# Second attention: the probabilities scaled by their inverse row sums on ScalarE, one step later, in place of VectorE

## The chip, the core and the metric

The kernel runs on one core of one Trainium2 chip. The time is device microseconds (us) of one execution. The core's engines run their own instruction streams in order and meet only through semaphores: TensorE (PE in the profile; PEld is its weight load), VectorE (DVE), ScalarE (ACT), GpSimd (POOL) and SyncE (SP, which issues DMAs here).

## The reference, cut to what matters

Two layers of a decoder trunk on 512 positions of width 1024: a forgetting attention, a gated MLP, then a second attention (MLA, with a low-rank latent and a rotary part) and another MLP. The change lies in the second attention. For each of 16 heads and each block of 128 queries it computes

```
s = einsum('bqhd,bkhd->bhqk', qn, k_nope) + einsum('bqhr,bkr->bhqk', qr, k_rope)
p = masked_softmax(s * scale, causal_mask(start, S))      # exp(s - max) / row sum
o = einsum('bhqk,bkhd->bqhd', p, v)
```

A head has four query blocks. With the causal mask, block b of a head needs (b + 1) x 128 keys, so its probabilities are a 128x128, 128x256, 128x384 or 128x512 tile. There are 64 such units in the second attention.

## The kernel before, in words

All matrices are held in pairs of a rounded part and a rest (`gh` and `gl`, `hh` and `hl`, `wh` and `wl`), and each product is three matmuls. Weights come by DMA into `raw`, ScalarE copies them to `wh` (`split`, L520) and VectorE subtracts to get `wl` (L824).

The second attention is a software pipeline written out by hand: `mla_step(t, s, ...)` exists once for TensorE, ScalarE and VectorE, with t a pair of heads and s from 0 to 7 the unit within the pair (four units a head; b is s mod 4). Within a step every engine also does its part of the next head's projections (`fill`). In step s:

- TensorE runs a few projection matmuls (L1232), the scores of unit s (L1361, mask L1368), then transposes the normalised probabilities of unit s-2 (`turn`, L1381), which wait for the semaphore `pn` and for a free transpose bank (`tr_lo`). At b = 2 it also multiplies the finished head by its values (`weighted`, L1399).
- VectorE takes the row maximum of unit s (L950), then `normalise` of unit s-1: the reciprocal of the row sums (L958) and the multiplication of the probabilities in place (L960, which raises `pn`). Then it takes the rest of the transposed unit s-2 (`turned`, L965). At b = 1 follow a weight split (L824) and the rotary product (L1151); at b = 2 the rest of q (L1156), a weight split (L824) and the rest of k (L1163); at b = 3 the rest of v (L1183) and of the head's output (L971).
- ScalarE copies the transposed unit s-2 (`turned`, L604), then takes the exponential of unit s with the row maximum as a per-partition bias and the row sums as an accumulated output (`exp`, L597; the profile shows the accumulator's read as a second entry). At b = 1 follow a weight split (L520) and a copy of q (L751); at b = 2 the copy of v (L783), of q (L757), a weight split (L520) and two copies of k and v (L761, L762); at b = 3 the head's output (L611).

The order on each engine is the order of this code. While the first half of the stage runs, GpSimd computes the modulation of the last MLP from weights that it fetches itself (`ada_buf`, `ada_acc`); it reads and writes SBUF only. The probabilities are in four buffers in turn: three parts of `tmp`, and `diag` for the 512 wide ones.

Of the kernel before, what the change touches and what calls it, by code (L numbers as in the profile page):

```python
# [11 lines left out]
ACT = mybir.ActivationFunctionType  # L12
# [3 lines left out]
P = 128  # L16
# [3 lines left out]
QB = S // P  # L20
# [43 lines left out]
U_FOX, U_MLA = 0, HEADS * QB  # L64
# [50 lines left out]
def build(nc, x, c, ada_w, ada_b, fox_w_in, fox_b_f, fox_w_o, mla_w_a, mla_g_q, mla_g_kv,  # L115
# [7 lines left out]
    with ExitStack() as ctx:  # L123
        def sb(name, shape, dt):
            return ctx.enter_context(nc.sbuf_tensor(name, shape, dt))

        def sem(name):
            return ctx.enter_context(nc.semaphore(name))
# [37 lines left out]
        rsum = sb("rsum", [P, 8], F32)  # L166
        rinv = sb("rinv", [P, 8], F32)
# [31 lines left out]
        def v_half(g, j):  # L199
            return v_all(g).rearrange("p (k d) -> p k d", d=P)[:, :, j * HD:(j + 1) * HD]  # L200

        def tr_half(bk):
            return TR[bk][:, 0:QB * HD].rearrange("p (k d) -> p k d", d=HD)
# [6 lines left out]
        def tr_at(u):  # L210

            return u if u == 0 else u + 1
# [10 lines left out]
        prob = [tmp[:, 0, :], tmp[:, 1, :], tmp[:, 5, :], diag[:, :]]  # L223
# [11 lines left out]
        def first(i):  # L235
            return isinstance(i, int) and i == 0

        def turned_unit(i, s):

            return None if first(i) and s < 2 else s - 2  # L240

        def done_head(i, s):

            return None if first(i) and s < QB else s // QB - 1
# [52 lines left out]
        expd = sem("expd")  # L297
        rinv_s = sem("rinv_s")
        pn = sem("pn")
# [212 lines left out]
        def _(act):  # L512
# [78 lines left out]
            def exp(u, unit):  # L591

                nc_ = (u % QB + 1) * P
                act.wait_ge(nmax_s, unit + 1)


                act.activation(prob[u % 4][:, 0:nc_], SC[u % 2][:, 0:nc_], ACT.Exp,  # L597
                               bias=nmax[:, u % 8:u % 8 + 1], accum_out=rsum[:, u % 8:u % 8 + 1]
                               ).then_inc(expd, 1)

            def turned(h, b, r, bk):

                act.wait_ge(tr_r, r + 1)
                act.activation(pt_view(gh, h, b), TR[bk][:, 0:(b + 1) * P].rearrange("p (k q) -> p k q", q=P),  # L604
                               ACT.Copy).then_inc(tr_hi, 1)

            def o_take(h, t, hd):

                act.wait_ge(pv, hd + 1)
                rows = slice(h * HD, (h + 1) * HD)  # L610
                act.activation(tile(gh, t)[rows, :], OV[h][rows, :], ACT.Copy).then_inc(o_hi, 1)  # L611
# [28 lines left out]
            def split_after(n0, i, per, nxt):  # L640

                act.wait_ge(mm, i * per + (n0 + 1))
                if nxt is None:
                    split(n0 + 2, i, per)
                else:
                    split(nxt + n0 + 2)
# [102 lines left out]
            def mla_nope(n_q):  # L749
                act.wait_ge(mm, n_q + 1)  # L750
                act.activation(mq[0:HD, :], PJ[T_MLA % 2][0:HD, :], ACT.Copy).then_inc(nope, 1)  # L751

            def mla_take(h, par):

                act.wait_ge(nope, h + 1)
                act.wait_ge(rot, h + 1)
                act.activation(q_tile(gh, par), mq, ACT.Copy, scale=MLA_SCALE).then_inc(ev_a, 1)  # L757

            def mla_take_kv(par, n_kv):
                act.wait_ge(mm, n_kv + 1)  # L760
                act.activation(k_tile(gh, par)[0:HD, :], PJ[(T_MLA + 1) % 2][0:HD, :], ACT.Copy).then_inc(k_hi, 1)  # L761
                act.activation(vT[0:HD, :], PJ[(T_MLA + 1) % 2][HD:P, :], ACT.Copy).then_inc(ev_a, 1)  # L762
# [4 lines left out]
            split_after(C_MLA + 1, 0, 0, 0)  # L767
            mla_take_kv(0, C_MLA + 1)

            def mla_step(t, s, fill, nxt):  # L770

                j, b = s // QB, s % QB
                R = t * (2 * MLA_TR) + R_MLA
                n0 = C_MLA + 2 * (j + 1)
                v = turned_unit(t, s)
                if v is not None and v < 8:
                    r = MLA_TR * (v // QB) + tr_at(v % QB)
                    turned(v // QB % 2, v % QB, R + r, (R_MLA + r) % 2)
                if s < 8:
                    exp(s, t * 8 + (U_MLA + s))  # L780
                if s < 8 and b == 2:
                    act.wait_ge(tr_r, R + (MLA_TR * j + 2))
                    act.activation(v_half(gh, j), tr_half((R_MLA + MLA_TR * j + 1) % 2), ACT.Copy  # L783
                                   ).then_inc(tr_hi, 1)
                h = done_head(t, s)
                if b == 3 and h is not None:
                    o_take(h % 2, t + h // 2, t * 2 + (H_MLA + h))
                if fill and b == 1:
                    split_after(n0, t, 4, nxt)
                    mla_nope(t * 4 + n0)  # L790
                if fill and b == 2:
                    mla_take(t * 2 + (j + 1), 1 - j)
                    split_after(n0 + 1, t, 4, nxt)
                    mla_take_kv(1 - j, t * 4 + (n0 + 1))
# [21 lines left out]
        def _(dve):  # L816
            def f32(ap):
                return ap.bitcast(F32)
# [8 lines left out]
            def split_after(n0, i, per, nxt):  # L827
                if nxt is None:
                    split(n0 + 2, i, per)
                elif nxt + n0 + 2 < C_END:  # L830
                    split(nxt + n0 + 2)
# [115 lines left out]
            def maximum(u, unit):  # L947
                nc_ = (u % QB + 1) * P
                dve.wait_ge(score, unit + 1)
                dve.tensor_reduce(nmax[:, u % 8:u % 8 + 1], SC[u % 2][:, 0:nc_], AX.X, ALU.max, negate=True  # L950
                                  ).then_inc(nmax_s, 1)

            def normalise(u, unit):

                nc_ = (u % QB + 1) * P
                c = slice(u % 8, u % 8 + 1)
                dve.wait_ge(expd, unit + 1)
                dve.reciprocal(rinv[:, c], rsum[:, c]).then_inc(rinv_s, 1)  # L958
                dve.wait_ge(rinv_s, unit + 1)
                dve.tensor_scalar(prob[u % 4][:, 0:nc_], prob[u % 4][:, 0:nc_], rinv[:, c], None,  # L960
                                  ALU.mult).then_inc(pn, 1)

            def turned(h, b, r, bk):
                dve.wait_ge(tr_hi, r + 1)
                dve.tensor_tensor(pt_view(gl, h, b), TR[bk][:, 0:(b + 1) * P].rearrange("p (k q) -> p k q", q=P),  # L965
                                  f32(pt_view(gh, h, b)), ALU.subtract).then_inc(tr_lo, 1)

            def o_take(h, t, hd):
                dve.wait_ge(o_hi, hd + 1)
                rows = slice(h * HD, (h + 1) * HD)  # L970
                dve.tensor_tensor(tile(gl, t)[rows, :], OV[h][rows, :], f32(tile(gh, t)[rows, :]), ALU.subtract  # L971
                                  ).then_inc(o_lo, 1)
# [199 lines left out]
            def mla_step(t, s, fill, nxt):  # L1172
                j, b = s // QB, s % QB
                R = t * (2 * MLA_TR) + R_MLA
                n0 = C_MLA + 2 * (j + 1)
                t0 = t * 4 + (T_MLA + 2 * (j + 1))
                if s < 8:
                    maximum(s, t * 8 + (U_MLA + s))
                if s <= 8 and (s or not first(t)):
                    normalise(s - 1, t * 8 + (U_MLA + s - 1))  # L1180
                if s < 8 and b == 3:
                    dve.wait_ge(tr_hi, R + (MLA_TR * j + 2))
                    dve.tensor_tensor(v_half(gl, j), tr_half((R_MLA + MLA_TR * j + 1) % 2),  # L1183
                                      f32(v_half(gh, j)), ALU.subtract).then_inc(tr_lo, 1)
                v = turned_unit(t, s)
                if v is not None and v < 8:
                    r = MLA_TR * (v // QB) + tr_at(v % QB)
                    turned(v // QB % 2, v % QB, R + r, (R_MLA + r) % 2)
                h = done_head(t, s)
                if b == 3 and h is not None:  # L1190
                    o_take(h % 2, t + h // 2, t * 2 + (H_MLA + h))
                if fill and b == 1:
                    split_after(n0, t, 4, nxt)
                    mla_rotate(t * 2 + (j + 1), t * 4 + n0)
                if fill and b == 2:
                    mla_take(1 - j, t0)
                    split_after(n0 + 1, t, 4, nxt)
                    mla_take_kv(t * 2 + (j + 1), 1 - j, t0 + 1)
# [425 lines left out]
```

## Time and profile before

| | us |
|---|---|
| median of 3 runs | 1536.11 (1535.33 to 1536.22) |
| the profiled execution's own time | 1533.59 |
| its span, first to last instruction | 1531.9 |
| PE busy in the span | 1380.0 (90%) |
| DVE busy | 942.4 (62%) |
| ACT busy | 596.8 (39%) |
| POOL busy | 456.4 (30%) |

The busy shares are means over the whole program. The second attention is a stage of about 200 us in it, near 884 to 1087 us of the span, and what the change is worth has to be read there. A busy PE is counted with pipelined matmuls, so 90% is not 90% of its peak.

### The profile page before, as it was taken

The numbers are of one execution on the slowest core, as the hardware profiler recorded it, in microseconds if no ns is written. First come the engines' busy times: TensorE is split into PE (matmuls) and PEld (weight loads), VectorE is DVE, ScalarE is ACT, GpSimd is POOL, SyncE is SP. The second block draws the span as 40 slices with busy tenths as digits, with TensorE's granted clock in tenths as the row PEclk, the third lists the DMA queues.
The fourth block names the chain that finished last, engine by engine and source line by source line (L and its number), as shares of the span: only waits on it lengthen the run. The fifth ranks groups of instructions, "written<-read, shape, count | busy, mean of one in ns | idle before, by whom it ended". The sixth has DMA issues, their size and how long they took to land.

```text
span 1531.9 us, 20845 instructions
## 1 busy us (share of the span) xinstructions
PE 1380.0 (90%) x6287; PEld 1086.3 (71%) x6303; DVE 942.4 (62%) x1398; ACT 596.8 (39%) x1051; POOL 456.4 (30%) x452
## 2 busy tenths in 40 slices
PE   6699999979699999999987587788979999999997
PEld 2567777758478788888865466666867888888885
DVE  2648778544677876653337679878446767675323
ACT  4434444432344334332223255566334444432222
POOL 2058887005888820000008888400000000000000
PEclk8799999987799999999978789999889999999998
DMA  9434443103456533323333333212122333333331
GB/s 335 155 95 114 127 118 110 56 15 107 119 152 168 158 101 97 99 88 101 90 85 95 89 98 98 51 31 55 40 82 69 96 96 96 96 96 92 97 101 67
DMA packets 228312, 154.50 MB, mean 101 GB/s; under 512 B 29597, under 2 KB 216946, under 8 KB 227250
## 3 DMA queue, kind: packets, MB, share of 16 engines
q1 hardware_dynamic: 217522, 116.26, 26.1%
q0 software_dynamic: 10752, 37.75, 8.6%
q8 instruction: 22, 0.36, 0.1%
q14 instruction: 16, 0.13, 0.0%
HBM read 151.89 MB, written 2.10 MB: 101 GB/s over the span
## 4 chain that ended last, share of the span: by engine, by line
PE 72%; DVE 13%; issue 7%; ACT 5%; SPq 1%; DMA 1%; ACTq 0%; DVEq 0%
PE pj L1232 60%; PE ov L1399 2%; PE sc L1361 2%; DVE nmax L950 2%; ACT wh L520 2%; PE tr L1381 2%; PE sc L1280 2%; DVE wl L824 2%; DVE hl L860 1%; DVE tmp L866 1%; DMA first_ada<-in_ada_w_dram 1%; DVE diag L960 1%; PE ov L1274 1%; DVE tmp L1151 1%; DVE diag L849 1%
## 5 line engine op out<-in xcount | busy, mean ns | idle before, releaser
L824 DVE TENSOR_TENSOR wl<-raw,wh 128x1024 fp32r<-128x1024 f32 (+2 forms) x215 | 267.4, 1244 | 325.0 <-ACT wh L520 324.0
L1232 PE MATMUL pj<-hh,wh 128*128 128x512 f32 x1000 | 410.2, 410 | 58.5 <-DVE gl L1156 9.6
L520 ACT ACTIVATE wh<-raw 128x1024 fp32r<-128x1024 f32 (+2 forms) x215 | 205.4, 956 | 505.2 <-PE pj L1232 503.1
L1232 PE MATMUL pj<-hh,wl 128*128 128x512 f32 x1000 | 397.4, 397 | 0.0
L1232 PE MATMUL pj<-hl,wh 128*128 128x512 f32 x1000 | 397.4, 397 | 0.0
L1232 PEld LDWEIGHTS pj<-hh,wh 128*128 128x128 f32 x1000 | 192.0, 192 | 118.7 <-issue 36.7
L1232 PEld LDWEIGHTS pj<-hh,wl 128*128 128x128 f32 x1000 | 192.3, 192 | 41.9
L456 POOL DMA_DIRECT2D ada_buf<-in_ada_w_dram x96 | 76.3, 794 | 483.9 <-PE sc L1280 345.1
L1232 PEld LDWEIGHTS pj<-hl,wh 128*128 128x128 f32 x1000 | 193.2, 193 | 35.7 <-issue 0.2
L1232 PE MATMUL pj<-gh,wh 128*128 128x512 f32 x512 | 204.5, 399 | 3.3 <-DVE gl L971 2.3
L1232 PE MATMUL pj<-gh,wl 128*128 128x512 f32 x512 | 202.5, 396 | 0.0
L1232 PE MATMUL pj<-gl,wh 128*128 128x512 f32 x512 | 202.3, 395 | 0.0
L483 POOL TENSOR_TENSOR ada_buf<-ada_buf,csil 128x768 f32<-128x768 f32 x96 | 143.6, 1496 | 10.4 <-DMA ada_buf<-in_ada_w_dram 7.4
L485 POOL TENSOR_TENSOR ada_buf<-ada_buf 128x384 f32<-128x384 f32 x96 | 120.1, 1251 | 7.5
L1232 PEld LDWEIGHTS pj<-gh,wh 128*128 128x128 f32 x512 | 98.3, 192 | 24.0 <-DVE gl L971 2.7
L1232 PEld LDWEIGHTS pj<-gh,wl 128*128 128x128 f32 x512 | 97.8, 191 | 20.5
L1232 PEld LDWEIGHTS pj<-gl,wh 128*128 128x128 f32 x512 | 97.8, 191 | 19.3
L604 ACT ACTIVATE gh<-tr 128x128 fp32r<-128x128 f32 (+3 forms) x128 | 55.9, 437 | 128.6 <-PE tr L1381 127.0
L950 DVE TENSOR_REDUCE nmax<-sc 128x1 f32<-128x128 f32 (+3 forms) x128 | 61.9, 484 | 62.3 <-PE sc L1368 61.3
L1053 DVE SCALAR_TENSOR_TENSOR tmp<-pj,conv,tmp 128x510 f32<-128x510 f32 x88 | 65.9, 748 | 11.9 <-DVE tmp L1050 1.5
L597 ACT ACTIVATE tmp<-sc,nmax 128x128 f32<-128x128 f32 (+2 forms) x96 | 45.4, 473 | 65.5 <-DVE nmax L950 65.5
L692 ACT ACTIVATE tmp<-pj,conv 128x512 f32<-128x512 f32 x88 | 67.2, 763 | 0.0
(166 smaller groups left out, 1708.8 us busy)
## 6 DMA issues: line engine op xcount, KB each, us to landing
raw<-in_ffn_w_in_dram SPq DMA_DIRECT2D x88, 512.0 KB, 3.8
ada_buf<-in_ada_w_dram POOLq DMA_DIRECT2D x96, 384.0 KB, 3.9
raw<-in_ffn_w_out_dram SPq DMA_DIRECT2D x32, 448.0 KB, 3.3
raw<-in_fox_w_in_dram SPq DMA_DIRECT2D x24, 512.0 KB, 3.9
first_ada<-in_ada_w_dram SPq DMA_DIRECT2D x8, 1024.0 KB, 10.1
raw<-in_ffn_w_out_dram SPq DMA_DIRECT2D x16, 512.0 KB, 3.5
first_ada<-in_ada_w_dram SPq DMA_DIRECT2D x1, 4096.0 KB, 24.7
raw<-in_fox_w_o_dram SPq DMA_DIRECT2D x8, 512.0 KB, 3.5
```

The costliest lines, as they stand in the source:

```text
L456: pool.dma_start(ada_buf[:, half, :, :], src).then_inc(ada_in[half], 16)
L483: pool.tensor_tensor(buf, buf, coef.to_broadcast([P, AK, AG]), ALU.mult).then_inc(ada_step, 1)
L485: pool.tensor_tensor(buf[:, 0:2, :], buf[:, 0:2, :], buf[:, 2:4, :], ALU.add).then_inc(ada_step, 1)
L520: act.activation(wh[:, n0 % 2, 0:kt, :], raw[:, n0 % 2, 0:kt, :], ACT.Copy).then_inc(w_hi, 1)
L597: act.activation(prob[u % 4][:, 0:nc_], SC[u % 2][:, 0:nc_], ACT.Exp, bias=nmax[:, u % 8:u % 8 + 1], accum_out=rsum[:, u % 8:u % 8 + 1]).t ...
L604: act.activation(pt_view(gh, h, b), TR[bk][:, 0:(b + 1) * P].rearrange("p (k q) -> p k q", q=P), ACT.Copy).then_inc(tr_hi, 1)
L692: act.activation(y, PJ[(T + j) % 2][:, :], ACT.Identity, bias=ccol(l, 3, f), scale=ccol(l, 2, f)).then_inc(ev_a, 1)
L824: dve.tensor_tensor(wl[:, n0 % 2, 0:kt, :], raw[:, n0 % 2, 0:kt, :], f32(wh[:, n0 % 2, 0:kt, :]), ALU.subtract).then_inc(w_lo, 1)
L950: dve.tensor_reduce(nmax[:, u % 8:u % 8 + 1], SC[u % 2][:, 0:nc_], AX.X, ALU.max, negate=True).then_inc(nmax_s, 1)
L1053: dve.scalar_tensor_tensor(out=y[:, 2:S], in0=bk[:, 0:S - 2], scalar=ccol(l, 0, f), in1=y[:, 2:S], op0=ALU.mult, op1=ALU.add).then_inc(ev_ ...
L1232: ins = pe.matmul(bank_[:, :], (wl if term == 2 else wh)[:, s, kt, :], (rl if term == 1 else rh)(kt), start=start and j == 0, stop=stop an ...
L1280: ins = pe.matmul(SC[0][:, t:t + 1], ada_acc[:, t * P:(t + 1) * P], ones[:, 0:1], start=True, stop=True)
```

## The change

In the second attention, VectorE's step keeps the reciprocal (`inverse`) and no longer multiplies. ScalarE gets a new function, `scaled`, which multiplies the probabilities of unit s-1 in place by their inverse row sums, given to the activation as a per-partition scale, and raises `pn`. It stands in ScalarE's step s right behind the exponential of unit s. The first attention keeps `normalise` on VectorE.

```
+            def scaled(u, unit):
+                nc_ = (u % QB + 1) * P
+                act.wait_ge(rinv_s, unit + 1)
+                act.activation(prob[u % 4][:, 0:nc_], prob[u % 4][:, 0:nc_], ACT.Copy,
+                               scale=rinv[:, u % 8:u % 8 + 1]).then_inc(pn, 1)
...
                 if s < 8:
                     exp(s, t * 8 + (U_MLA + s))
+                if s <= 8 and (s or not first(t)):
+                    scaled(s - 1, t * 8 + (U_MLA + s - 1))
...
+            def inverse(u, unit):
+                c = slice(u % 8, u % 8 + 1)
+                dve.wait_ge(expd, unit + 1)
+                dve.reciprocal(rinv[:, c], rsum[:, c]).then_inc(rinv_s, 1)
...
                 if s <= 8 and (s or not first(t)):
-                    normalise(s - 1, t * 8 + (U_MLA + s - 1))
+                    inverse(s - 1, t * 8 + (U_MLA + s - 1))
```

Below stands what an engine's stream holds in the loop over head pairs, before and after. The numbers are those of each kernel's own lines: L774 is `scaled`, and L792 of the changed kernel is L783 of the one before. First ScalarE, from the exponential of the 384 wide unit (b = 2) to the copies of the next head's k and v, before:

```order
L597 ACTIVATE tmp,rsum<-sc,nmax 128x384
L782 REGISTER_ALU
L783 ACTIVATE gh<-tr 128x4x64
L755 ISA
L757 ACTIVATE gh<-tmp 128x512
L642 REGISTER_ALU
L517 ISA
L520 ACTIVATE wh<-raw 128x256
L761 ACTIVATE gh<-pj 64x512
L762 ACTIVATE tmp<-pj 64x512
```

The same place on ScalarE after the change:

```order
L597 ACTIVATE tmp,rsum<-sc,nmax 128x384
L774 ACTIVATE tmp<-tmp,rinv 128x256
L791 REGISTER_ALU
L792 ACTIVATE gh<-tr 128x4x64
L755 ISA
L757 ACTIVATE gh<-tmp 128x512
L642 REGISTER_ALU
L517 ISA
L520 ACTIVATE wh<-raw 128x256
L761 ACTIVATE gh<-pj 64x512
L762 ACTIVATE tmp<-pj 64x512
```

One activation, the scaling of the 256 wide unit, has come in between the exponential and five copies.

Then ScalarE from the exponential of the 512 wide unit (b = 3) into the next head's first two units, before:

```order
L597 ACTIVATE diag,rsum<-sc,nmax 128x512
L609 REGISTER_ALU
L611 ISA
L611 ACTIVATE gh<-ov 64x512
L603 REGISTER_ALU
L604 ACTIVATE gh<-tr 128x3x128
L594 REGISTER_ALU
L597 ACTIVATE tmp,rsum<-sc,nmax 128x128
L603 REGISTER_ALU
L604 ACTIVATE gh<-tr 128x4x128
```

and after:

```order
L597 ACTIVATE diag,rsum<-sc,nmax 128x512
L774 ACTIVATE tmp<-tmp,rinv 128x384
L609 REGISTER_ALU
L611 ISA
L611 ACTIVATE gh<-ov 64x512
L603 REGISTER_ALU
L604 ACTIVATE gh<-tr 128x3x128
L594 REGISTER_ALU
L597 ACTIVATE tmp,rsum<-sc,nmax 128x128
L774 ACTIVATE diag<-diag,rinv 128x512
L603 REGISTER_ALU
L604 ACTIVATE gh<-tr 128x4x128
```

The scaling of the 384 wide unit now stands ahead of the copy of the head's output (L611), and that of the 512 wide unit behind the exponential of the next head's first unit.

VectorE at b = 3, from the row maximum to the copy of v's rest, before:

```order
L950 TENSOR_REDUCE nmax<-sc 128x1
L958 RECIPROCAL rinv<-rsum 128x1
L960 TENSOR_SCALAR tmp<-tmp,rinv 128x384
L1182 REGISTER_ALU
L1183 TENSOR_TENSOR gl<-tr,gh 128x4x64
```

and after (L959 is the row maximum, L966 the reciprocal, L1197 the rest of v):

```order
L959 TENSOR_REDUCE nmax<-sc 128x1
L966 RECIPROCAL rinv<-rsum 128x1
L1196 REGISTER_ALU
L1197 TENSOR_TENSOR gl<-tr,gh 128x4x64
```

The multiplication is gone from VectorE; nothing else on it has moved. TensorE's, GpSimd's and SyncE's streams hold the same instructions in the same order.

## Rows read from the trace of the kernel before

**Rows 1.** Windows, all engines: busy us (x count), granted clock, DMA share, GB/s.
```profile
core 0: us, PE busy (x) PEld busy (x) DVE busy (x) ACT busy (x) POOL busy (x), PEclk, DMA share, GB/s
892.86:977.23 84.37, 65.70 (x348) 51.43 (x346) 74.99 (x139) 45.01 (x120) 68.55 (x71) 0.95 0.35 94
977.23:1058.88 81.65, 70.28 (x399) 55.78 (x399) 65.70 (x162) 53.17 (x141) 0.00 (x0) 1.00 0.15 34
```

**Rows 2.** Timeline, line L1183, once a head: start us, duration us.
```profile
892.86 0.42 DVE L1183 TENSOR_TENSOR gl<-tr,gh 128x256 fp32r<-128x256 f32 x1
...
977.23 0.42 DVE L1183 TENSOR_TENSOR gl<-tr,gh 128x256 fp32r<-128x256 f32 x1
...
1072.15 0.41 DVE L1183 TENSOR_TENSOR gl<-tr,gh 128x256 fp32r<-128x256 f32 x1
1083.05 0.42 DVE L1183 TENSOR_TENSOR gl<-tr,gh 128x256 fp32r<-128x256 f32 x1
```

**Rows 3.** Timeline, ScalarE, one head; in brackets idle before, and its releaser.
```profile
1007.63 0.58 ACT L597 ACTIVATE tmp<-sc,nmax 128x384 f32<-128x384 f32 x1 [1.31 <-DVE nmax L950]
...
1008.21 0.38 ACT L783 ACTIVATE gh<-tr 128x256 fp32r<-128x256 f32 x1
1008.47 0.63 ACT L757 ACTIVATE gh<-tmp 128x512 fp32r<-128x512 f32 x1
...
1009.90 0.59 ACT L762 ACTIVATE tmp<-pj 64x512 f32<-64x512 f32 x1
...
1011.93 0.69 ACT L597 ACTIVATE diag<-sc,nmax 128x512 f32<-128x512 f32 x1 [1.03 <-DVE nmax L950]
...
1012.61 0.58 ACT L611 ACTIVATE gh<-ov 64x512 f32 x1
...
1014.27 0.37 ACT L597 ACTIVATE tmp<-sc,nmax 128x128 f32<-128x128 f32 x1 [0.38 <-DVE nmax L950]
1015.65 0.60 ACT L604 ACTIVATE gh<-tr 128x512 fp32r<-128x512 f32 x1 [0.92 <-PE tr L1381]
1016.15 0.47 ACT L597 ACTIVATE tmp<-sc,nmax 128x256 f32<-128x256 f32 x1
...
1016.60 0.52 ACT L520 ACTIVATE wh<-raw 128x384 fp32r<-128x384 f32 x1
```

**Rows 4.** Timeline, VectorE, the same head, and one row maximum of the next.
```profile
1010.62 0.68 DVE L1163 TENSOR_TENSOR gl<-pj,gh 64x512 fp32r<-64x512 f32 x1 [0.46 <-ACT tmp L762]
...
1013.36 0.68 DVE L971 TENSOR_TENSOR gl<-ov,gh 64x512 f32 x1 [0.27 <-ACT gh L611]
1013.97 0.27 DVE L950 TENSOR_REDUCE nmax<-sc 128x1 f32<-128x128 f32 x1
...
1017.15 0.56 DVE L824 TENSOR_TENSOR wl<-raw,wh 128x384 fp32r<-128x384 f32 x1 [0.17 <-ACT wh L520]
...
1025.67 0.29 DVE L950 TENSOR_REDUCE nmax<-sc 128x1 f32<-128x128 f32 x1
```

**Rows 5.** Timeline, TensorE, the transposes of two 512 wide units.
```profile
1015.00 0.62 PE L1381 MATMUL tr<-ident,diag 128*128 128x128 f32 x4
...
1026.81 0.65 PE L1381 MATMUL tr<-ident,diag 128*128 128x128 f32 x4 [0.21 <-DVE diag L960]
```

**Rows 6.** Windows of line L960 alone: length, DVE busy (x count), clock, DMA, GB/s.
```profile
892.86:977.23 84.37, 20.63 (x25) 0.95 0.35 94
977.23:1058.88 81.65, 10.82 (x29) 1.00 0.15 34
```

**Rows 7.** Windows of line L824 alone, same columns.
```profile
892.86:977.23 84.37, 12.57 (x12) 0.95 0.35 94
977.23:1058.88 81.65, 6.84 (x14) 1.00 0.15 34
```

**Rows 8.** Windows of line L1156 alone, same columns.
```profile
892.86:977.23 84.37, 6.48 (x6) 0.95 0.35 94
977.23:1058.88 81.65, 4.85 (x7) 1.00 0.15 34
```

More of the change, by code:

```diff
@@ L956, in normalise @@
                 c = slice(u % 8, u % 8 + 1)
-                dve.wait_ge(expd, unit + 1)
-                dve.reciprocal(rinv[:, c], rsum[:, c]).then_inc(rinv_s, 1)
+                inverse(u, unit)
                 dve.wait_ge(rinv_s, unit + 1)
```

## The prediction

> **What bounds the kernel now.** I read the busy shares first, and they mislead here: over the program VectorE is busy 62% and ScalarE 39%, which invites moving work from the one to the other. So I cut the second attention out by windows, once while GpSimd works beside it and once after [rows 1]. In the first stretch VectorE is busy 74.99 of 84.37 us, in the second 65.70 of 81.65 us. TensorE is at 78% and 86%, ScalarE at 53% and 65%. The reader is to see that VectorE is the fullest engine but never full, and that TensorE is not the bound.
>
> The length of a head comes from one instruction that every head has, line L1183 [rows 2]. From 892.86 to 977.23 us lie six heads, 14.06 us each; from there to 1072.15 us eight, of which the first seven fill the second window of [rows 1]: 81.65 / 7 = 11.66 us; the last interval, where no next head is prepared, takes 10.90 us.
>
> Then I followed one undisturbed head in the timeline of ScalarE and VectorE and asked at each idle time who ended it. It is a relay between two engines, each of which waits for the other in turn. ScalarE waits 1.31 us and 1.03 us for row maxima of VectorE [rows 3]; VectorE waits 0.46 us for ScalarE's last copy of k and v (L762), 0.27 us for its copy of the head's output (L611) and 0.17 us for its weight split (L520) [rows 4]. So although ScalarE idles some 4 us a head ((81.65 - 53.17) / 7) [rows 1], there are stretches where what ScalarE does is what the next VectorE instruction waits for. The question is whether the four new activations of a head fall into its idle time or into those stretches.
>
> **The change part by part.** Removed from VectorE: four multiplications a head, 10.82 / 7 = 1.55 us undisturbed [rows 6]. Kept: the reciprocals. Added on ScalarE: four activations of the same four widths, from SBUF to SBUF, with a per-partition operand. The trace before has no such instruction. Its nearest rows are the exponentials, of the same tiles and also with one per-partition operand: 0.37, 0.47, 0.58 and 0.69 us for 128 to 512 columns [rows 3]. From below: the plain 512 wide copy (L604) takes 0.60 us [rows 3], 0.09 us less; I take the exponentials, for the operand's sake, and keep 0.09 us less for each as the other end. An activation's successor starts before it ends: L783 is 0.38 us long and L757 starts 0.26 us behind it [rows 3]. So a new activation in a busy queue costs its length less about 0.1 us. (The Trainium skill, ScalarE: Activation LUTs, What ACT_TABLE_LOAD costs, gives 280 ns and 0.833 ns per element for one with one pointer operand and an overlap of 93 ns; the estimate from it is 0.39 to 0.71 us each, and the sum below would come out within 1 us of mine.)
>
> Now the place of each, by the width of the tile that it scales.
>
> 256 wide, behind the exponential of 1007.63 us. From there to the end of L762 at 1010.49 us ScalarE's copies follow each other without idle time, and VectorE's L1163 starts on that end [rows 3, 4]; the next row maximum is queued behind L1163. All of it moves by 0.47 - 0.10 = 0.37 us.
>
> 384 wide, behind the exponential of 1011.93 us and ahead of L611. VectorE's L971 waits for L611 already [rows 4], and behind L971 stands the row maximum of the next head's first unit. What VectorE saves in front of it only lengthens that wait. Price 0.58 - 0.10 = 0.48 us.
>
> 512 wide, behind the exponential of 1014.27 us. TensorE's transposes of this unit come 1.03 us behind the row maximum of 1013.97 us in this head, and 1.14 us in the next (1026.81 against 1025.67) [rows 4, 5]. Afterwards: 0.30 us from that row maximum to the exponential, 0.37 us for the exponential with its accumulator's read (the one of 1011.93 us holds the queue 0.68 us and is 0.69 us long) [rows 3], 0.69 us for the scaling and 0.05 us for the signal: 1.41 us. ScalarE's idle 0.92 us before L604 [rows 3] is spent on it, but L604 waits for these very transposes, so it moves by 0.38 and 0.27 us.
>
> 128 wide, behind the exponential of 1016.15 us and ahead of the weight split L520, for which VectorE's L824 waits [rows 3, 4]: 0.37 - 0.10 = 0.27 us.
>
> None of the four falls into free time. Sum: 0.37 + 0.48 + 0.38 + 0.27 = 1.50 us in one kind of head and 1.39 us in the other, 1.45 us on average; with the cheaper activation 1.45 - 4 x 0.09 = 1.09 us. VectorE's 1.55 us become idle time, since each of its saved pieces stands ahead of a wait for ScalarE. TensorE's other transposes stand behind several matmul groups and have room for the later `pn`.
>
> Eight undisturbed heads: 8 x 1.45 = 11.6 us.
>
> Six heads beside GpSimd. Here VectorE's instructions that work in SBUF alone are stretched. Against the undisturbed rate per head, L960 took 20.63 - 6 x 1.546 = 11.4 us more [rows 6], L824 12.57 - 6 x 0.977 = 6.7 us [rows 7], L1156 6.48 - 6 x 0.693 = 2.3 us [rows 8]: 20.4 us together, of which 84.37 - 6 x 11.66 = 14.4 us, a share of 0.71, show in the length of the heads. L960's part goes. What stays, 9.0 us, I let land at the same share, 6.4 us. The stretch would take 6 x (11.66 + 1.45) + 6.4 = 85.1 us against 84.37: +0.7 us. So the stalls that the change removes pay for its price there, and no more.
>
> The last interval has no copies for a next head; the 384 and 512 wide scalings keep their places in it, 0.48 + 0.33 = 0.8 us. Ahead of the first L1183 lie two scalings (0.27 + 0.37), behind the last one the 512 wide one (0.33): 1.0 us.
>
> Sum: 11.6 + 0.7 + 0.8 + 1.0 = +14.1 us, on the profiled execution 1533.6 + 14.1 = 1547.7 us. That execution is 2.5 us below the median of 1536.1 us; the forecast is made on the median: 1550 us. Its own range: with the cheaper activations 8 x 1.09 - 1.5 (6 x 12.75 + 6.4 - 84.37) + 1.2 gives +8 us; with 1.50 us everywhere and all 9.0 us of stalls landing 12.0 + 3.6 + 1.8 gives +17 us: 1544 to 1553 us.
>
> **The rivals.** First, VectorE is the bound of this stage and ScalarE takes the work in its idle 4 us a head. For it: VectorE's 89% beside GpSimd, the four new activations need only 1.7 us in a queue, and L960 alone was stretched by 11.4 us. Then 0.71 x 11.4 = 8.1 us go in the first stretch and about 0.1 us a head in the second (1.14 against 1.03) [rows 4, 5]: 1536.1 - 9 = 1527 us, faster. The Trainium skill stands on its side: SBUF — State Buffer, Who interferes with whom, says that `tensor_scalar` in its two-port mode and a GpSimd instruction shut each other out of a shared port pair for a whole instruction, while ScalarE never waits for anyone. The trace agrees as far as it goes: L960's 25 took 20.63 us beside GpSimd where 25 undisturbed ones would take 25 x 10.82 / 29 = 9.3 us. Against the rival: the removal is in my sum, and the idle 4 us lie where ScalarE waits for VectorE, not where the new activations stand. It decides if the gaps at L1163, L971 and L824 don't grow.
>
> Second, the two sides cancel: the cheaper activations (+8.7 us over eight heads), and VectorE's new slack takes up the 9.0 us of stalls that remain, so that the first stretch falls to 6 x 12.75 = 76.5 us (-7.9 us); with 1.2 us at the ends about +2 us, 1538 us. For it: L1156 and L824 at b = 2 stand ahead of L1163, which then waits longer for ScalarE. Against: L824 at b = 1 has nothing to wait for behind it but its own row maximum.
>
> Third, TensorE's clock. In the first stretch TensorE idles (84.37 - 65.70) / 6 = 3.1 us a head and the granted clock is 0.95 in the mean, so that part of it ran at the lower of its two levels, 1.2 GHz; in the second it idles 1.6 us a head and has 2.4 GHz throughout, 1.00 [rows 1]. Afterwards it idles 3.1 us there too. If the second stretch then gets 0.95, 0.05 of its 80 us of matmuls (eight heads) is 4 us, for the most part in TensorE's own slack, and the next stage may begin at the lower level: 3 to 8 us more, 1553 to 1558 us, middle 1556.
>
> That the change doesn't do what it says is no rival: the streams show four multiplications gone and four activations come per head.
>
> **How the numbers follow.** Forecast 0.66, first rival 0.13, second 0.13, third 0.08. A measurement of this kernel tells about 0.2%, 3 us, from no change, that is 1533.0 to 1539.2 us. Faster takes the first rival and a little of the second, 0.14; same most of the second, 0.10; slower the forecast, the third and the rest, 0.76. The range from 1535 to 1558 us leaves out the first rival, a little of the second's faster side and the third's far end, together under 0.2.
>
> **What would show it.** In the profile after: L1183's distance at 13.1 us a head in the stretch without GpSimd (11.66 before) and near 14.2 beside it. VectorE's waits for L762, L611 and L520 longer by 0.3 to 0.5 us each, and its busy time down by some 1.55 us a head, with no gain. The scalings at 0.37 to 0.72 us, starting right behind the exponentials without waiting for the reciprocal. The 512 wide transposes 1.4 us behind their head's first row maximum. I am wrong if undisturbed heads take 11.7 us or less, or if the stretch beside GpSimd falls under 80 us.

## The result, and the profile after

The changed kernel takes 1553.33 us in the median of seven runs (1543.58 to 1558.81) against 1535.33 us (1530.78 to 1540.66) for the kernel before on the same chip. The ratio is 1.0108 with an interval of 1.0076 to 1.0139, so 12 to 21 us slower; the medians differ by 18 us. The forecast was 1550 us, +14 us, with a range of 1535 to 1558 us. The profiled execution took 1553.33 us, its span 1551.7 us.

The two windows of the stage, one beside GpSimd's work and one without, answer to [rows 1]. Columns are busy us (x instructions) of each engine, then granted clock, DMA share and GB/s:

```profile
888.56:968.59 80.03, 61.45 (x288) 48.50 (x286) 50.78 (x96) 46.14 (x119) 64.99 (x68) 0.84 0.35 90
968.59:1061.32 92.73, 72.58 (x403) 58.02 (x402) 55.12 (x136) 65.62 (x168) 0.00 (x0) 0.98 0.13 26
```

The first holds five heads, the second seven. VectorE (the third busy figure) fell from 89% to 63% beside GpSimd and from 80% to 59% without, ScalarE rose from 53% and 65% to 58% and 71%. Neither of the two is near full, and every head is longer. Line L1197, once a head, answers to L1183 of [rows 2]; columns are start and duration:

```profile
888.56 0.40 DVE L1197 TENSOR_TENSOR gl<-tr,gh 128x256 fp32r<-128x256 f32 x1
...
968.59 0.40 DVE L1197 TENSOR_TENSOR gl<-tr,gh 128x256 fp32r<-128x256 f32 x1
...
1074.72 0.40 DVE L1197 TENSOR_TENSOR gl<-tr,gh 128x256 fp32r<-128x256 f32 x1
...
1102.14 0.40 DVE L1197 TENSOR_TENSOR gl<-tr,gh 128x256 fp32r<-128x256 f32 x1
```

Eight undisturbed heads from 968.59 to 1074.72 us take 13.27 us each (13.1 was forecast). The five beside GpSimd take 16.0 us each (14.06 before, 14.2 forecast). From first to last it is 213.6 us against 190.2 us [rows 2].

One undisturbed head of the changed kernel, all three engines in order of time, shows the four places:

```profile
1008.29 0.69 ACT L597 ACTIVATE diag<-sc,nmax 128x512 f32<-128x512 f32 x1 [1.04 <-DVE nmax L959]
...
1008.97 0.60 ACT L774 ACTIVATE tmp<-tmp,rinv 128x384 f32<-128x384 f32 x1
...
1010.37 0.69 DVE L985 TENSOR_TENSOR gl<-ov,gh 64x512 f32 x1 [1.39 <-ACT gh L611]
...
1011.10 0.29 DVE L959 TENSOR_REDUCE nmax<-sc 128x1 f32<-128x128 f32 x1
...
1011.78 0.71 ACT L774 ACTIVATE diag<-diag,rinv 128x512 f32<-128x512 f32 x1
...
1012.62 0.65 PE L1395 MATMUL tr<-ident,diag 128*128 128x128 f32 x4 [0.37 <-ACT diag L774]
...
1014.25 0.40 ACT L774 ACTIVATE tmp<-tmp,rinv 128x128 f32<-128x128 f32 x1
...
1015.10 0.56 DVE L833 TENSOR_TENSOR wl<-raw,wh 128x384 fp32r<-128x384 f32 x1 [0.46 <-ACT wh L520]
...
1017.00 0.58 ACT L597 ACTIVATE tmp<-sc,nmax 128x384 f32<-128x384 f32 x1 [1.30 <-DVE nmax L959]
...
1017.58 0.49 ACT L774 ACTIVATE tmp<-tmp,rinv 128x256 f32<-128x256 f32 x1
...
1020.38 0.68 DVE L1177 TENSOR_TENSOR gl<-pj,gh 64x512 fp32r<-64x512 f32 x1 [0.46 <-ACT tmp L762]
```

None of the four scalings has idle time ahead of it: each stands right behind the exponential's accumulator read, and what follows on ScalarE is later for it. From the 384 wide exponential to L1177 it is now 3.38 us, against 2.99 us to L1163 before [rows 3, 4]. VectorE's waits at L985 and L833 have grown from 0.27 and 0.17 us [rows 4] to 1.39 and 0.46 us. The wait for L762 has not grown: it was 0.46 us at L1163 [rows 4] and is 0.46 us at L1177. The 512 wide transposes come 1.52 us behind their row maximum (1.03 and 1.14 us before) [rows 4, 5].

VectorE's largest waits over seven undisturbed heads, before and after; columns are who waits for whom, us in total, times, longest:

```profile
DVE gl L1156 <- ACT gh L757: 5.3, 7, 0.8
DVE gl L1163 <- ACT tmp L762: 3.2, 7, 0.5
DVE gl L971 <- ACT gh L611: 2.5, 7, 0.4
DVE gl L965 <- ACT gh L604: 1.8, 7, 0.3
DVE wl L824 <- ACT wh L520: 1.2, 7, 0.2
```

```profile
DVE gl L1170 <- ACT gh L757: 10.8, 7, 1.5
DVE gl L985 <- ACT gh L611: 9.1, 7, 1.4
DVE gl L979 <- ACT gh L604: 8.1, 7, 1.4
DVE gl L1177 <- ACT tmp L762: 3.3, 7, 0.5
DVE wl L833 <- ACT wh L520: 3.2, 7, 0.5
DVE nmax L959 <- PE sc L1382: 2.1, 5, 0.5
```

The first list adds up to 14.0 us, the second to 36.6 us: 3.2 us more a head. That is the 1.55 us of multiplication that VectorE no longer does plus the 1.63 us by which the head is longer. All of the freed time became waiting. The lists also show where the delay of the 256 wide tile is waited for: at the copy of q (L757; up to 0.8 us a time before, up to 1.5 us now), one wait ahead of L1177 and in the same run of copies.

### The profile page after: what moved, and what is told of

Same layout as the page of the kernel before. It is cut to its first block, busy times and chain, and to the rows that moved or that the text cites. A ratio compares the mean times of both kernels' runs of the same rounds, so it can differ in the third digit from the quotient of the medians.

```text
span 1551.7 us, 20867 instructions
## 1 busy us (share of the span) xinstructions
PE 1387.7 (89%) x6303; PEld 1089.8 (70%) x6303; DVE 910.9 (59%) x1334; ACT 625.4 (40%) x1115; POOL 455.2 (29%) x452
## 4 chain that ended last, share of the span: by engine, by line
PE 69%; DVE 12%; ACT 9%; issue 7%; SPq 1%; DMA 1%; DVEq 1%; ACTq 0%
PE pj L1246 58%; PE sc L1375 2%; PE ov L1413 2%; ACT wh L520 2%; DVE nmax L959 2%; PE tr L1395 2%; DVE wl L833 2%; PE sc L1294 2%; DVE hl L869 1%; ACT tmp L597 1%; ACT tmp L774 1%; DVE tmp L875 1%; DMA first_ada<-in_ada_w_dram 1%; PE sc L1380 1%; PE ov L1288 1%
## 5 line engine op out<-in xcount | busy, mean ns | idle before, releaser
L833 DVE TENSOR_TENSOR wl<-raw,wh 128x1024 fp32r<-128x1024 f32 (+2 forms) x215 | 272.3, 1267 | 328.2 <-ACT wh L520 327.5
L604 ACT ACTIVATE gh<-tr 128x128 fp32r<-128x128 f32 (+3 forms) x128 | 55.8, 436 | 123.1 <-PE tr L1395 121.6
L959 DVE TENSOR_REDUCE nmax<-sc 128x1 f32<-128x128 f32 (+3 forms) x128 | 62.1, 485 | 72.8 <-PE sc L1382 71.6
L979 DVE TENSOR_TENSOR gl<-tr,gh 128x128 fp32r<-128x128 f32 (+3 forms) x128 | 61.3, 479 | 22.2 <-ACT gh L604 22.1
```

Source lines behind the costliest of these rows:

```text
L833: dve.tensor_tensor(wl[:, n0 % 2, 0:kt, :], raw[:, n0 % 2, 0:kt, :], f32(wh[:, n0 % 2, 0:kt, :]), ALU.subtract).then_inc(w_lo, 1)
```

## Experiments

The measure in most of them is the length of an undisturbed head, since it repeats to a few hundredths of a us from one pair of heads to the next while whole runs of one kernel scatter by 10 to 16 us. Heads come in two slightly different kinds in turn, so an even number is taken. The theory is called the relay: ScalarE and VectorE wait for each other in turn, and a new activation costs what it delays the ScalarE instruction behind it for which VectorE waits. Rivals: the cost is that TensorE gets the normalised tile later (late hand-over), or ScalarE's added busy time counts wherever it stands (occupancy).

**One width at a time.** Four kernels, made from the changed one; each scales one width on ScalarE and leaves the other three on VectorE, with a semaphore `pa` of its own for ScalarE's tiles. The line that chooses (the rest of the edit is left out here):

```
-                if s <= 8 and (s or not first(t)):
+                if s <= 8 and (s or not first(t)) and (s - 1) % 4 in ON_ACT:      # ON_ACT = (0,), (1,), (2,) or (3,)
                     scaled(s - 1, t * 8 + (U_MLA + s - 1))
```

> Only the 128 wide units are scaled on ScalarE, behind the exponential as in the change; the other three stay on VectorE. The number to read is the length of an undisturbed head (no GpSimd work beside it), 11.66 us before and 13.27 us after the change. Relay theory (a scaling costs what it delays the ScalarE instruction behind it for which VectorE waits): 0.27 to 0.30 us, 11.95 us. Late hand-over theory (the cost is that TensorE gets the normalised tile later): the 128 wide tile's transposes have room, 11.66 to 11.75 us. Occupancy theory (ScalarE's added busy time counts, wherever it stands): a share of 0.40 / 2.21 of 1.6 us, 11.95 us.

> Only the 256 wide units are scaled on ScalarE. Undisturbed head: relay theory +0.37 to 0.40 us, 12.05 us; late hand-over theory 11.66 us, since these transposes stand behind the next scores and have room; occupancy theory 0.50 / 2.21 of 1.6 us, 12.02 us.

> Only the 384 wide units are scaled on ScalarE. Undisturbed head: relay theory +0.48 to 0.65 us by the wait of VectorE for the copy of the head's output, 12.1 to 12.3 us; late hand-over theory up to +0.4 us, as these transposes waited in the kernel before too, 12.05 us; occupancy theory 0.60 / 2.21 of 1.6 us, 12.1 us.

> Only the 512 wide units are scaled on ScalarE. Undisturbed head: relay theory +0.3 to 0.5 us, and here by way of TensorE's transposes, 12.0 to 12.15 us; late hand-over theory most of the 1.6 us is here, 12.5 us or more; occupancy theory 0.71 / 2.21 of 1.6 us, 12.2 us. If the four single costs add up to 1.6 us, the places act one behind the other on one chain; if they add up to much less, they work only together.

First and last of six undisturbed heads, the line that answers to L1183, for 128, 256, 384 and 512:

```profile
980.08 0.42 DVE L1210 TENSOR_TENSOR gl<-tr,gh 128x256 fp32r<-128x256 f32 x1
...
1051.57 0.42 DVE L1210 TENSOR_TENSOR gl<-tr,gh 128x256 fp32r<-128x256 f32 x1
```

```profile
987.18 0.42 DVE L1210 TENSOR_TENSOR gl<-tr,gh 128x256 fp32r<-128x256 f32 x1
...
1059.36 0.42 DVE L1210 TENSOR_TENSOR gl<-tr,gh 128x256 fp32r<-128x256 f32 x1
```

```profile
983.99 0.40 DVE L1210 TENSOR_TENSOR gl<-tr,gh 128x256 fp32r<-128x256 f32 x1
...
1056.89 0.40 DVE L1210 TENSOR_TENSOR gl<-tr,gh 128x256 fp32r<-128x256 f32 x1
```

```profile
985.14 0.42 DVE L1210 TENSOR_TENSOR gl<-tr,gh 128x256 fp32r<-128x256 f32 x1
...
1057.64 0.42 DVE L1210 TENSOR_TENSOR gl<-tr,gh 128x256 fp32r<-128x256 f32 x1
```

Divided by six: 11.92, 12.03, 12.15 and 12.08 us. Against 11.64 us (of the quiet kernel below; 11.66 us over the odd number of seven heads of [rows 1]) the widths cost 0.28, 0.39, 0.51 and 0.44 us, together 1.62 us; the four at once cost 1.63 us. So they act one behind the other on one chain. The 256 wide tile alone refutes late hand-over as the whole cause; occupancy is not refuted by these four, its shares (0.29, 0.36, 0.43, 0.51) are too near.

**The queue without the hand-over.** Against the kernel before, on ScalarE:

```
                 if s < 8:
                     exp(s, t * 8 + (U_MLA + s))
+                if s <= 8 and (s or not first(t)):
+                    nc_ = ((s - 1) % QB + 1) * P
+                    act.activation(hh[:, 4 + s % 4, 0:nc_], hh[:, 4 + s % 4, 0:nc_].bitcast(F32), ACT.Copy,
+                                   scale=inv_n[:, 0:1])
```

> The kernel before, with the multiplication left on VectorE, and at the four places of the change an activation of the same width on ScalarE that scales a scratch tile and that nothing waits for. So ScalarE's queue is as long as after the change, but the normalised probabilities come as early as before. Undisturbed head: relay theory 0.37 + 0.48 + 0.27 = 1.1 to 1.3 us more (the 512 wide one falls into ScalarE's idle time when no transposes wait for it), 12.8 to 13.0 us; late hand-over theory 11.66 us; occupancy theory 13.2 us or more.

```profile
983.03 0.42 DVE L1187 TENSOR_TENSOR gl<-tr,gh 128x256 fp32r<-128x256 f32 x1
...
1060.13 0.42 DVE L1187 TENSOR_TENSOR gl<-tr,gh 128x256 fp32r<-128x256 f32 x1
```

Six heads at 12.85 us: +1.21 us, although nothing waits for these activations and the 512 wide transposes again come 1.14 us behind their row maximum (1036.89 to 1038.03 us). So 1.2 of the 1.63 us are the place in ScalarE's queue; the 128, 256 and 384 wide tiles alone had cost 1.18 us together. The rest, 0.42 us, is close to the 0.44 us that the 512 wide tile alone cost; it is the one that TensorE waits for.

**One place earlier.** Against the changed kernel: the same work on ScalarE, ahead of the exponential (shown); VectorE's reciprocal goes ahead of its row maximum in the same way (left out here).

```
+                if s <= 8 and (s or not first(t)):
+                    scaled(s - 1, t * 8 + (U_MLA + s - 1))
                 if s < 8:
                     exp(s, t * 8 + (U_MLA + s))
-                if s <= 8 and (s or not first(t)):
-                    scaled(s - 1, t * 8 + (U_MLA + s - 1))
```

> All four scalings on ScalarE as in the change, but one place earlier in its step: ahead of the exponential instead of behind it, and VectorE's reciprocal ahead of its row maximum. ScalarE's work is the same. Relay theory: the 256, 384 and 512 wide ones fall into the idle time in which ScalarE waits for a row maximum; what stays is 0.27 us for the 128 wide one and up to 0.1 us for each reciprocal that now stands ahead of a row maximum: undisturbed head 12.0 to 12.3 us. Late hand-over theory: the tiles come an exponential earlier, 0.4 to 0.7 us each, 12.5 us. Occupancy theory: 13.2 us.

```profile
1008.26 0.41 DVE L1197 TENSOR_TENSOR gl<-tr,gh 128x256 fp32r<-128x256 f32 x1
...
1056.87 0.41 DVE L1197 TENSOR_TENSOR gl<-tr,gh 128x256 fp32r<-128x256 f32 x1
```

The last four undisturbed heads, all at a granted clock of 1.00, take 12.15 us: 0.51 us over the kernel before, against 1.63 us behind the exponential. With the two heads ahead of them, from 983.68 us, at a clock of 0.93, it is 12.20 us, +0.56 us. With the same four activations this ends the occupancy theory. A variant with the 256 and 384 wide tiles alone ahead of the exponential:

> Only the 256 and the 384 wide units are scaled on ScalarE, ahead of the exponential; the 128 and the 512 wide stay on VectorE. Relay theory: both fall into ScalarE's idle time, what stays is up to 0.1 us for each of the two reciprocals ahead of a row maximum: undisturbed head 11.65 to 11.85 us. Occupancy theory: 1.10 / 2.21 of 1.6 us, 12.45 us.

```profile
984.29 0.41 DVE L1210 TENSOR_TENSOR gl<-tr,gh 128x256 fp32r<-128x256 f32 x1
...
1055.58 0.41 DVE L1210 TENSOR_TENSOR gl<-tr,gh 128x256 fp32r<-128x256 f32 x1
```

Six heads at 11.88 us, +0.24 us: near the upper end of what was expected, 0.03 us over it, and far from 12.45 us. Behind the exponential the two cost 0.90 us.

The whole times of these kernels, one run each, say little beside that scatter. Against the kernel before on the same chip they are 1540.76, 1532.11, 1534.91 and 1531.33 us for one width at a time (128 to 512; before 1530.92 us), 1549.36 us for the scratch tile and 1533.74 us for one place earlier (before 1525.31 us), and 1530.77 us for the two tiles ahead (before 1533.14 us, median of 13).

**Without GpSimd's work.** The modulation of the last MLP is left out, in the kernel before and in the changed one.

```
-            for k in range(1, SUBS):
+            for k in range(1, SUBS - 1):
                 pool.wait_ge(ada_cols, k)
...
-                pe.wait_ge(ada_used, AH * k)
+                pe.wait_ge(ada_used, AH * min(k, SUBS - 2))
```

> The kernel before, leaving out the computation of the last MLP's modulation on GpSimd (its loads and its arithmetic; the values of the MLP before it are used instead), so that nothing runs on GpSimd during the second attention. Every full head should take 11.66 us, from the first; the six heads beside GpSimd took 14.06 us each, so the stage should be 6 x 2.4 = 14 us shorter, and some 2 us more for its start.

> The changed kernel with the same part left out. Relay theory: 13.27 us for every full head, so that the change costs 1.6 us in each of 14 heads, 22 to 24 us in the whole stage. If instead the change's cost beside GpSimd had a cause of its own (its heads took 16.0 us there, 1.95 us more than before), the difference between these two quiet kernels is smaller than the 23.4 us between the two loud ones from the first to the last L1183.

The line L1183 of the quiet kernel before, and its counterpart in the quiet changed kernel, first and last of the stage (for the one before also both ends of a run of twelve heads):

```profile
871.69 0.42 DVE L1183 TENSOR_TENSOR gl<-tr,gh 128x256 fp32r<-128x256 f32 x1
883.38 0.42 DVE L1183 TENSOR_TENSOR gl<-tr,gh 128x256 fp32r<-128x256 f32 x1
...
1023.06 0.42 DVE L1183 TENSOR_TENSOR gl<-tr,gh 128x256 fp32r<-128x256 f32 x1
...
1047.25 0.42 DVE L1183 TENSOR_TENSOR gl<-tr,gh 128x256 fp32r<-128x256 f32 x1
```

```profile
866.82 0.40 DVE L1197 TENSOR_TENSOR gl<-tr,gh 128x256 fp32r<-128x256 f32 x1
...
1066.35 0.41 DVE L1197 TENSOR_TENSOR gl<-tr,gh 128x256 fp32r<-128x256 f32 x1
```

Twelve heads at 11.64 us before. First to last 175.6 against 199.5 us: the change costs 24.0 us in the quiet stage (22 to 24 expected). With GpSimd it cost 23.4 us in the first pair of profiles (213.6 against 190.2). So GpSimd's price for the stage was 190.2 - 175.6 = 14.6 us before (14 expected) and 213.6 - 199.5 = 14.1 us after: taking the multiplication off VectorE saved nothing there that this pair could show. The whole runs differ by 21.9 us (1519.29 against 1497.36, one run each).

**The changed kernel once more**, unedited.

> The changed kernel once more, for its scatter. Undisturbed heads again 13.1 and 13.4 us in turn. The heads beside GpSimd differ from execution to execution, since it hangs on where GpSimd's and VectorE's instructions meet; first to last L1183's counterpart 213.6 us in the first profile, 199.5 us without GpSimd. If the added 14 us come again within 3 us, GpSimd's price is a steady one; if they are 9 or 19 us, one profile can't tell a saving of a few us there.

```profile
886.86 0.40 DVE L1197 TENSOR_TENSOR gl<-tr,gh 128x256 fp32r<-128x256 f32 x1
...
1096.05 0.41 DVE L1197 TENSOR_TENSOR gl<-tr,gh 128x256 fp32r<-128x256 f32 x1
```

First to last 209.2 us, so GpSimd's price is 9.7 us this time, at the same undisturbed heads (13.12 and 13.41 us). A saving beside GpSimd of 0.5 us by the one profile and 4.9 us by the other: its size stays open. For the account below, the windows of the weight split (L833) and then of L1170, the counterpart of L1156, alone, over the six heads from the first (length, VectorE's busy us, count, granted clock, DMA share, GB/s); they answer to [rows 7, 8]:

```profile
886.86:974.77 87.91, 12.95 (x12) 0.87 0.35 91
```

```profile
886.86:974.77 87.91, 5.36 (x6) 0.87 0.35 91
```

**A shorter relay.** If ScalarE's queue is part of the relay, pieces that nobody waits for soon should leave it, or go where ScalarE idles. All multiplications are back on VectorE; against the kernel before (cut):

```
+                if fill and b == 1:
+                    split_after(n0, t, 4, nxt)
                 if s < 8:
                     exp(s, t * 8 + (U_MLA + s))
-                if s < 8 and b == 2:
-                    act.wait_ge(tr_r, R + (MLA_TR * j + 2))
-                    act.activation(v_half(gh, j), ...).then_inc(tr_hi, 1)
...
                 if fill and b == 1:
-                    split_after(n0, t, 4, nxt)
                     mla_nope(t * 4 + n0)
                 if fill and b == 2:
                     mla_take(t * 2 + (j + 1), 1 - j)
                     split_after(n0 + 1, t, 4, nxt)
+                    act.wait_ge(tr_r, R + (MLA_TR * j + 2))
                     mla_take_kv(1 - j, t * 4 + (n0 + 1))
+                if s < 8 and b == 2:
+                    act.wait_ge(tr_r, R + (MLA_TR * j + 2))
+                    act.activation(v_half(gh, j), ...).then_inc(tr_hi, 1)
```

> The kernel before (all multiplications on VectorE) with two pieces of ScalarE's queue moved out of the relay: the copy of v (L783) goes behind the copies of k and v, and the weight split of b = 1 (L520) goes ahead of the exponential. Relay theory: VectorE's waits for L762 and for L520 each end about 0.25 us earlier, undisturbed head 11.64 - 0.5 = 11.15 us, some 7 us over 15 heads, about 1528 us against 1535 us. If VectorE's own busy time of 10.2 us a head were the bound, nothing or at most 0.2 us would be gained.

> As the one with the shortened relay, and the 256 and the 384 wide units are scaled on ScalarE ahead of the exponential. Relay theory: no further gain, undisturbed head 11.15 to 11.35 us, since the multiplications removed from VectorE stand ahead of its waits; faster than the shortened relay alone only if VectorE's busy time has become the bound there, then 10.9 us. Against the kernel before 3 to 7 us faster.

```profile
984.49 0.42 DVE L1185 TENSOR_TENSOR gl<-tr,gh 128x256 fp32r<-128x256 f32 x1
...
1051.12 0.42 DVE L1185 TENSOR_TENSOR gl<-tr,gh 128x256 fp32r<-128x256 f32 x1
```

```profile
976.92 0.41 DVE L1212 TENSOR_TENSOR gl<-tr,gh 128x256 fp32r<-128x256 f32 x1
...
1045.01 0.41 DVE L1212 TENSOR_TENSOR gl<-tr,gh 128x256 fp32r<-128x256 f32 x1
```

Six heads at 11.11 us (11.15 expected) for the shorter relay, and 11.35 us with the two scalings. The first takes 1524.89 us in the median of eight runs against 1533.14 us for the kernel before on the same chip, ratio 0.9945 (0.9922 to 0.9967); the second 1523.46 us in five, ratio 0.9936 (0.9923 to 0.9949). Both beat both kernels, by 5 to 12 us (some 7 expected) and by 8 to 12 us (3 to 7 expected); between the two the intervals tell nothing. VectorE's busy time was no bound here: undisturbed it is 65.70 / 7 = 9.4 us a head [rows 1], not the 10.2 us of the expectation, and the head got 0.53 us shorter with the same work on VectorE. The second's undisturbed heads are longer by 0.24 us, as in the pair without the shorter relay, so if it is not slower as a whole, it may gain beside GpSimd what it loses elsewhere; its stage took 180.0 us from first to last, the first's 186.9 us, in one profile each.

## Why the prediction was right, point by point

What bounds the stage: the relay, as forecast. Neither VectorE's nor ScalarE's busy time set the length of a head; 3.2 us of new VectorE waiting a head, the same four activations at two places, and the shorter relay show it. Of the signs that were named beforehand, one failed in its place: the wait for L762 did not grow; the wait for L757 ahead of it did. The wait for L611 grew by 1.12 us, not by 0.3 to 0.5 us.

The prices of the four places, forecast and measured alone: 128 wide 0.27 and 0.28 us; 256 wide 0.37 and 0.39; 384 wide 0.48 and 0.51; 512 wide 0.38 or 0.27 and 0.44. The sum was 1.45 us, measured 1.63 us. The 512 wide term is the mis-sized one. The forecast put 1.41 us between the row maximum and the transposes; 1.52 us were measured, in which the activation takes 0.71 us (0.69 forecast) and starts 0.68 us behind the row maximum (0.67). Most of the rest is the step from its end to TensorE, 1012.49 to 1012.62 us, 0.13 us. The forecast set 0.05 us and named no row for it; its own rows had 0.13 us from the end of L762 to L1163 [rows 3, 4].

The activations' length, taken from the exponentials, was right at 0.40 to 0.71 us:

```profile
L774 ACT ACTIVATE tmp<-tmp,rinv x48: 391/497/602, 878.8 to 1102.9; 128x128 f32<-128x128 f32 x16, 128x256 f32<-128x256 f32 x16, 128x384 f32<-128x384 f32 x16
L774 ACT ACTIVATE diag<-diag,rinv x16: 709/711/722, 891.6 to 1104.8; 128x512 f32<-128x512 f32 x16
```

(shortest, median and longest in ns, first and last start). The other end, the plain copy's 0.60 us, was 0.11 us too short. That copy (L604) has no per-partition operand and reads `tr`, not SBUF; L757, which reads SBUF and has no such operand either, takes 0.63 us at this width [rows 3], so most of the difference goes with the operand. The estimate that the prediction has in brackets, 0.39 to 0.71 us, agrees with these lengths; by it the sum would have come out about 0.1 us a head higher, 1.5 us in all, where the prediction says within 1 us.

Beside GpSimd the forecast was wrong. It put +0.7 us on six heads: the stall of the multiplications goes, the 9.0 us of the others stay and land at a share of 0.71. In the profile six heads from the first take 93.2 us (888.56 to 981.72), +8.8 us, in the repeat 87.9 us (886.86 to 974.77), +3.5 us. The windows of the weight split and of L1170 alone, beside GpSimd, in the first profile, columns as in the repeat's above:

```profile
888.56:968.59 80.03, 13.37 (x10) 0.84 0.35 90
```

```profile
888.56:968.59 80.03, 7.20 (x5) 0.84 0.35 90
```

Less 10 x 0.489 and 5 x 0.693 us, these two are stretched by 8.5 + 3.7 = 12.2 us, in the repeat (less 12 x 0.489 and 6 x 0.693 us) by 7.1 + 1.2 = 8.3 us, where the forecast had 9.0 us. So that the remaining stalls stay as they were was wrong in one profile and about right in the other. The step that failed in both is the share of 0.71. Six heads are longer than six undisturbed ones of 13.27 us by 13.5 us for those 12.2 us, and by 8.3 us for those 8.3 us: shares of 1.1 and 1.0. With the 0.16 us by which an undisturbed head was mis-sized, six times, this gives the +8.8 and +3.5 us.

The other kernels bear the share out. Where all four multiplications are on VectorE (the kernel before, the scratch tile, the shorter relay), the instructions of [rows 6, 7, 8] are together stretched by 20.4, 19.8 and 21.0 us over the first six heads, and these are 14.5, 16.2 and 17.6 us longer than undisturbed ones: shares of 0.71 to 0.84. Where none is (the change, its repeat, one place earlier), it is 12.2, 8.3 and 11.3 us of stretch for 13.5, 8.3 and 10.8 us: shares of 0.96 to 1.1. By these profiles the removal did take stretch away, nearly half of it, but the part that it took had cost the heads less than its size, and the part that stays shows in full. Why is not shown. These are single profiles, and the kernels that keep two or three widths on VectorE scatter from 7.5 to 17.9 us, so how much the change saves beside GpSimd is open.

The first rival, VectorE as the bound, fell with the undisturbed heads. Of its page in the Trainium skill (SBUF — State Buffer, Who interferes with whom) the part on ScalarE agrees with the trace: the scalings take 391 to 722 ns throughout the stage, beside GpSimd too, while VectorE's multiplication had doubled there [rows 6]. But taking that one instruction out of the contention took less off the heads than its stall was long.

The second rival, that the two sides cancel, fell on both: the activations had their full length, and the six heads beside GpSimd became longer, not 7.9 us shorter.

The third rival, TensorE's clock, came in small: 0.98 granted in the undisturbed stretch, where TensorE idles 2.9 us a head (1.6 before), and 0.84 beside GpSimd (0.95 before), so more of that stretch ran at 1.2 GHz. In the undisturbed heads of the changed kernel it cost nothing: the one from 1008.25 us, at 0.93, takes 13.41 us, those of its kind at 1.00 take 13.40 us. Behind the last L1183 the profiled executions differ by 0.7 us in the first pair and with the repeat, by 2.8 us in the quiet pair, so the 3 to 8 us that this rival put there did not come. The last interval, forecast at 10.90 + 0.8 = 11.7 us, took 11.74 us at 0.97 in the quiet changed kernel, 12.58 us at 0.86 in the first profile and 13.41 us at 0.74 in the repeat; that the clock is the cause there, and what it cost beside GpSimd, was not measured by itself.

That the total came so near is in part luck. From first to last L1183 the stage grew by 23.4 us (19.0 us in the repeat) where 11.6 + 0.7 + 0.8 = 13.1 us were forecast: 8.8 us (3.5) in the first six heads, 12.9 us (13.0) in the next eight, 1.7 us (2.5) in the last interval. Yet whole runs differ by 12 to 21 us. In the profiles of the changed kernel the first L1183 stands 4.3 and 6.0 us earlier, in the quiet pair 4.9 us earlier, where the forecast had 0.6 us later. The lead is there ahead of the first changed instruction: the stage's first rotary product starts at 867.36 and 871.53 us against 874.79 us, in the quiet pair at 852.46 against 855.99 us. The nine other kernels with GpSimd's work, whose code up to there is also the same, have it between 865.28 and 874.13 us, so the one profile of the kernel before is the latest of all. Whether the change plays a part in that or the scatter alone was not settled.

## What to carry to other kernels

Busy shares of 80% and 65% can belong to a stage that neither engine bounds: look for two engines that end each other's waits in turn, and price an instruction by what stands behind it in its queue, not by the idle time of its engine. Here the same four activations cost 1.63 us a head behind the exponential and 0.5 to 0.6 us ahead of it, where the engine waited for the most part anyway. The same reading gives the gain: moving one copy behind those that the other engine waits for, and one weight split ahead into idle time, made the kernel 0.55% faster with no work removed.

## What the runs showed of the hardware that was not expected

Stalls between VectorE and GpSimd did not leave the heads by as much as they left the instructions. With the 11.4 us of stretched multiplications off VectorE, the stretch that remained was 8.3 to 12.2 us over the first six heads, in place of some 20 us. But it lengthened the heads by as much as itself (shares of 0.96 to 1.1), where the 20 us had done so by 0.71 to 0.84. GpSimd's price for the stage went from 14.6 us to 14.1 us in one profile and 9.7 us in another. The remaining weight splits were stretched by 0.85 us each in the one (8.5 / 10) and 0.59 us in the other (7.1 / 12), against 0.56 us before (6.7 / 12), so that the stall moves on to them is not shown.
